# A two-layer decoder trunk on eight cores: sixteen first landing places, sums inside the last tile, edge columns masked, remainders on GpSimd

## The chip, the cores and the metric

The kernel runs on all eight cores of one Trainium2 chip. Each core computes 130 of the 1024 output tokens and reads for itself whatever it needs; the cores exchange nothing. The metric is the device time of the slowest core in microseconds (us).

## The reference

x is (1024, 1024), c a conditioning vector. The width is 1024, the channel mixer has 2816 channels.

```python
c_act = silu(c)
for l in range(2):
    sh_m, sc_m, gt_m, sh_f, sc_f, gt_f = split(c_act @ ada_w[l] + ada_b[l], 6)
    h = rmsnorm(x, norm_g[l, 0]) * (1 + sc_m) + sh_m
    # layer 0: retention (4 heads, rotary q and k, gated by silu(g)); layer 1: windowed attention
    y = retention(h) if l == 0 else swa_sink_attention(h, k_band, v_band)
    x = x + (1 + gt_m) * rmsnorm(y, norm_g[l, 1])
    h = rmsnorm(x, norm_g[l, 2]) * (1 + sc_f) + sh_f
    y = conv_ffn(h)        # up, causal conv of width 3, silu(gate) * val, down
    x = x + (1 + gt_f) * rmsnorm(y, norm_g[l, 3])
    if l == 0:
        k_band, v_band = shared_kv(x, kv_norm_g, kv_shift, kv_scale, kv_w)
```

## The kernel before

**Precision.** Every product is made in a format that takes fewer passes than float32, from a rounded part and a remainder: `three` issues weights high x tokens high, high x low and low x high. So each weight tile that lands is split: ScalarE copies it rounded into `w_split` (`feed` of ScalarE), and VectorE, or GpSimd for the tiles in `ON_POOL`, subtracts that from the raw tile (`feed` of VectorE and GpSimd). `w_split` has three places (`NW`), so a tile can be rounded once the products of the tile three back are done. The tokens in `H` and `h2` are split alike.

**The stream.** SyncE issues one list, `STREAM`: 216 weight tiles of 512 KB (128 x 1024 float32), 8 tiles of x turned, and 112 units. A unit is a 128 x 1024 block of the transposed conditioning matrices; VectorE multiplies it by silu(c), held on all partitions in `c_row`, and sums along the row (`units`), which gives one column of `mods`. `VECTORS` has 14 vectors of 8 units, the first two being the scale and shift of the first mixer (`sc_m0`, `sh_m0`). `UNITS_BEFORE` says how many units stand ahead of which tile; VectorE takes them just before it splits that tile. `_places` gives each item a landing place: three at first, five from the third tile of x turned, seven from the first up projection. SyncE waits until the item that held the place before is used.

**The stages**, in the order of the tiles: Q (8 tiles, queries, 260 window tokens), G (16, gate, written to DRAM after silu), K (8, keys, all 1024 tokens), XT (8, weighted tokens), V (16), OUT (16, output projection of the retention, in `OUT_ORDER`), `boundary(0)`, UP0 (44), DOWN0 (22), `boundary(1)`, KV (4), Q1 (8), attention, WO (8), `boundary(2)`, UP1 (44), DOWN1 (22), `boundary(3)`. A tile for 260 tokens is 8 x 3 products. TensorE, ScalarE, VectorE and GpSimd each have their list of instructions written by hand, in order, with semaphores between them.

**The start.** c is broadcast to 128 partitions by DMA and put through silu there. x of the window is squared and its mean over the channels made on TensorE. VectorE takes all 16 units of the first two vectors, then for each of eight row tiles k: `token_tmp` (x scaled), ScalarE adds the shift and rounds (`tokens_hi`), `token_lo` takes the remainder. Then come the products of tile 0 and, after it, tile 1.

**An end of a half layer**, `boundary(end)` for end 0 to 3. Of each y tile d, ScalarE makes the squares and the gated copy (`y_take`), VectorE the product with x, and adds the tile's three rows to a running sum (`fold`; tiles 0 to 6 are folded). `y_means` on TensorE then sums the folded rows and those of tile 7 over the channels (`column_sums`, one column each). VectorE reads the means, GpSimd takes the root, TensorE spreads it over the partitions (`root_spread`, with `keep_clock` products around it), VectorE scales y, adds it to x and scales x for the next layer (`scaled`). At end 0 tokens before the sequence must be zero: `shifted` adds `valid` times the shift over all 260 columns on VectorE, ScalarE rounds and GpSimd takes the remainder. At ends 1 and 2 ScalarE adds the shift and rounds, and `shifted` on VectorE takes the remainder. `first_pieces` makes the products of the next two weight tiles as each row tile is ready.

**The last head.** Each head of the retention is centered, divided by its deviation and gated; for head 3 this falls into the first OUT tiles: `center` at 0, `deviation` at 2, `normal` at 3, `gated_lo` at 4.

## Time and profile before

| | |
|---|---|
| median of three runs | 1007.87 us (1007.82 to 1008.9) |
| the profiled execution | 1011.49 us |
| its span, core 0 (slowest) | 1009.7 us; the cores lie from 992.8 to 1009.7 |
| granted clock, core 0 | mean 0.934 |
| busy, core 0 | PE 879.1, VectorE (DVE) 728.8, ScalarE (ACT) 445.8, GpSimd (POOL) 201.2 us |
| DMA | 192.86 MB, mean 191 GB/s |

A row of the timeline gives the start in us from the span's start, the length in us, the engine and the line of the kernel, the operation, what it writes and reads, and how many were merged; in brackets stands how long the engine was idle before it and which instruction ended that. PE is TensorE, PEld its weight loads. The granted clock is a share of full speed: 1.00 is 2.4 GHz, 0.50 is 1.2 GHz. The DMA share is the mean busy share of the 16 DMA engines.

### The profile page before, as it was taken

The numbers are of one execution on the slowest core, as the hardware profiler recorded it, in microseconds if no ns is written. First come the engines' busy times: TensorE is split into PE (matmuls) and PEld (weight loads), VectorE is DVE, ScalarE is ACT, GpSimd is POOL, SyncE is SP. The second block draws the span as 40 slices with busy tenths as digits, with TensorE's granted clock in tenths as the row PEclk, the third lists the DMA queues.
The fourth block names the chain that finished last, engine by engine and source line by source line (L and its number), as shares of the span: only waits on it lengthen the run. The fifth ranks groups of instructions, "written<-read, shape, count | busy, mean of one in ns | idle before, by whom it ended". The sixth has DMA issues, their size and how long they took to land.

```text
span 1009.7 us, 16044 instructions; the slowest of 8 cores (992.8 to 1009.7 us)
## 1 busy us (share of the span) xinstructions
PE 879.1 (87%) x6338; PEld 812.5 (80%) x6338; DVE 728.8 (72%) x1159; ACT 445.8 (44%) x815; POOL 201.2 (20%) x144
## 2 busy tenths in 40 slices
PE   2189889999999989988879999999888787999896
PEld 1068788887899989988869999989776365999885
DVE  3655465877758788976778887786688537899755
ACT  1144451222312223333526666635365434899652
POOL 0000000000000002211147767612000000355422
PEclk9589999999999999998989999999898567999899
DMA  8786764454278889868707676788334014687760
GB/s 237 240 261 176 195 194 111 130 166 125 85 206 268 258 274 287 269 195 263 230 21 224 229 231 236 228 270 295 105 125 138 9 44 124 197 260 264 238 210 23
DMA packets 58914, 192.86 MB, mean 191 GB/s; under 512 B 6101, under 2 KB 13655, under 8 KB 58583
## 3 DMA queue, kind: packets, MB, share of 16 engines
q1 hardware_dynamic: 48384, 176.18, 55.4%
q10 hardware_dynamic: 10455, 15.65, 6.0%
q8 instruction: 50, 0.82, 0.4%
q14 instruction: 25, 0.20, 0.1%
HBM read 188.08 MB, written 3.73 MB: 190 GB/s over the span
## 4 chain that ended last, share of the span: by engine, by line
PE 34%; DVE 31%; DMA 17%; issue 8%; ACT 7%; POOL 3%; ACTq 0%; DVEq 0%; POOLq 0%
DMA raw<-in_stream 15%; DVE w_split L1249 10%; PE ps L427 8%; PE ps L428 8%; PE ps L429 8%; DVE raw L1232 5%; ACT w_split L882 4%; PE ps L842 2%; DMA x_keys<-in_x 2%; PE ps L785 1%; DVE conv L1675 1%; PE ps L666 1%; PE ps L433 1%; DVE squares L1525 1%; POOL w_split L1810 1%
## 5 line engine op out<-in xcount | busy, mean ns | idle before, releaser
L1249 DVE TENSOR_TENSOR w_split<-raw,w_split 128x1024 fp32r<-128x1024 f32 x194 | 249.1, 1288 | 98.2 <-ACT w_split L882 96.9
L882 ACT ACTIVATE w_split<-raw 128x1024 fp32r<-128x1024 f32 x224 | 234.4, 1052 | 141.1 <-DMA raw<-in_stream 86.1
L427 PE MATMUL ps<-tokens,w_split 128*128 128x260 f32 (+1 forms) x448 | 145.8, 326 | 35.0 <-DVE w_split L1249 29.8
L1232 DVE SCALAR_TENSOR_TENSOR raw<-raw,c_row 128x1024 f32<-128x1024 f32 x112 | 142.7, 1284 | 40.6 <-DMA raw<-in_stream 40.3
L1810 POOL TENSOR_TENSOR w_split<-raw,w_split 128x1024 fp32r<-128x1024 f32 x30 | 73.6, 2453 | 420.1 <-ACT w_split L882 420.0
L429 PE MATMUL ps<-tokens,w_split 128*128 128x260 f32 (+1 forms) x448 | 143.0, 319 | 0.0
L428 PE MATMUL ps<-tokens,w_split 128*128 128x260 f32 (+1 forms) x448 | 142.5, 318 | 0.0
L427 PEld LDWEIGHTS ps<-tokens,w_split 128*128 128x128 f32 x448 | 86.3, 193 | 44.4 <-DVE w_split L1249 32.8
L427 PE MATMUL ps<-h_layer,w_split 128*128 128x260 f32 x384 | 109.6, 285 | 9.6 <-POOL h_layer L1828 4.9
L428 PE MATMUL ps<-h_layer,w_split 128*128 128x260 f32 x384 | 108.5, 283 | 0.0
L429 PE MATMUL ps<-h_layer,w_split 128*128 128x260 f32 x384 | 108.5, 283 | 0.0
L428 PEld LDWEIGHTS ps<-tokens,w_split 128*128 128x128 f32 x448 | 86.6, 193 | 5.9
L429 PEld LDWEIGHTS ps<-tokens,w_split 128*128 128x128 f32 x448 | 86.4, 193 | 5.3
L433 PE MATMUL ps<-h_layer,w_split 128*128 128x260 f32 x352 | 88.5, 292 | 2.2 <-DVE h_layer L1610 1.3
L434 PE MATMUL ps<-h_layer,w_split 128*128 128x260 f32 x352 | 86.9, 284 | 0.0
L427 PEld LDWEIGHTS ps<-h_layer,w_split 128*128 128x128 f32 x384 | 72.3, 188 | 12.5 <-issue 4.5
L427 PE MATMUL ps<-scores,w_split 128*128 128x260 f32 (+1 forms) x256 | 73.5, 287 | 6.3 <-DVE w_split L1249 6.3
L1836 POOL TENSOR_TENSOR conv<-conv 128x260 f32<-128x260 f32 (+1 forms) x44 | 62.8, 1427 | 54.0 <-DVE conv L1676 54.0
L428 PE MATMUL ps<-scores,w_split 128*128 128x260 f32 (+1 forms) x256 | 72.8, 284 | 0.0
L429 PE MATMUL ps<-scores,w_split 128*128 128x260 f32 (+1 forms) x256 | 72.7, 284 | 0.0
L429 PEld LDWEIGHTS ps<-h_layer,w_split 128*128 128x128 f32 x384 | 72.3, 188 | 0.0
L428 PEld LDWEIGHTS ps<-h_layer,w_split 128*128 128x128 f32 x384 | 72.2, 188 | 0.0
(210 smaller groups left out, 2025.4 us busy)
## 6 DMA issues: line engine op xcount, KB each, us to landing
raw<-in_stream SPq DMA_DIRECT2D x328, 512.0 KB, 5.1
raw<-in_xt SPq DMA_DIRECT2D x8, 512.0 KB, 5.5
x_keys<-in_x ACTq DMA_DIRECT2D x2, 1528.0 KB, 12.0
gs_dram<-spare ACTq DMA_DIRECT2D x16, 130.0 KB, 3.8
silu_g<-gs_dram ACTq DMA_DIRECT2D x1, 2080.0 KB, 11.2
x_keys<-in_x ACTq DMA_DIRECT2D x1, 1040.0 KB, 15.4
qtab<-in_qtab ACTq DMA_DIRECT2D x1, 1040.0 KB, 9.8
bias_dram<-bias_row ACTq DMA_DIRECT2D x1, 1040.0 KB, 13.1
```

The lines of the kernel that those rows point to most:

```text
L427: pe.matmul(o, wh, xh, start=first, stop=False)
L428: pe.matmul(o, wh, xl, start=False, stop=False)
L429: return pe.matmul(o, wl, xh, start=False, stop=last)
L433: pe.matmul(o, wh, x, start=first, stop=False)
L434: return pe.matmul(o, wl, x, start=False, stop=last)
L666: pe.matmul(bank(5)[:, 0:3 * P], ident, tab[:, 0:3 * P], start=True, stop=True)
L842: last = pe.matmul(bank(4 + b)[HD * half:HD * half + HD, 0:W], vtok[0:rows, j, b, P * t + HD * half:P * t + HD * half + HD], pT[0:rows, g ...
L882: act.activation(w_r[:, m % NW, 0, :], landed(act, PLACE[m]), ACT.Copy).then_inc(w_hi, 1)
L1232: v.scalar_tensor_tensor(r, r, 1.0, c_row, ALU.mult, ALU.mult, accum_out=mods[:, u:u + 1]).then_inc(unit_used, 1)
L1249: v.tensor_tensor(w_r[:, m % NW, 1, :], landed(v, PLACE[m]), w_r[:, m % NW, 0, :].bitcast(F32), ALU.subtract).then_inc(raw_used, 1)
L1810: gp.tensor_tensor(w_r[:, m % NW, 1, :], landed(gp, PLACE[m]), w_r[:, m % NW, 0, :].bitcast(F32), ALU.subtract).then_inc(raw_used_pool, 1)
L1836: gp.tensor_tensor(m, m, conv[:, f % 2, 0, 0:n_tok], ALU.mult).then_inc(f_mul, 1)
```

## The change

The stream and the places. The first eight units stand ahead of Q0, the next eight behind Q1. Each of these 16 lands in a place of its own inside `H`, which is not written yet. The weights have five places until G12, three until XT2, then as before. Units leave UP0 (11), and there are 3 ahead of XT2, 7 in OUT (5 before), 16 in DOWN0 (12) and 2 in WO.

```diff
-UNITS_BEFORE = {N_Q: 2 * KT, N_V: 11}
+FIRST = 2
+UNITS_BEFORE = {N_Q: KT, N_Q + FIRST: KT, N_V: 11}
...
+UNITS_BEFORE[N_XT + 2] = 3
...
-for _i in range(5):
-    UNITS_BEFORE[N_OUT + _i + 3] = 1
-for _i in range(11):
-    UNITS_BEFORE[N_UP0 + 4 * _i + 1] = 1
-for _i in range(12):
+for _i in range(7):
+    UNITS_BEFORE[N_OUT + _i + 7] = 1
+for _i in range(16):
     UNITS_BEFORE[N_DOWN0 + 1 + _i] = 1
+for _i in range(2):
+    UNITS_BEFORE[N_WO + 5 + _i] = 1
...
-PLACES = [(PLACE[N_UP0], 7), (PLACE[N_XT + 2], 5), (0, 3)]
+KTAB_PLACES = (3, 7)
+UNIT_PLACES = 8
+N_KTAB = N_G + 12
+PLACES = [(PLACE[N_UP0], range(7)), (PLACE[N_XT + 2], range(5)), (PLACE[N_KTAB], range(3)), (0, (0, 1, 2, 3, 7))]
...
-        n = next(b for start, b in PLACES if i >= start)
-
-        r = min(range(n), key=lambda r: last[r] + 8 * (STREAM[last[r]][0] == "tokens") if r in last else -1)
+        if STREAM[i][0] == "unit" and STREAM[i][1] < 2 * KT:
+            made.append((UNIT_PLACES + STREAM[i][1], 0, None))
+            continue
+        those = next(b for start, b in PLACES if i >= start)
+
+        r = min(those, key=lambda r: last[r] + 8 * (STREAM[last[r]][0] == "tokens") if r in last else -1)
...
+            sp.dma_start(x_k[:, :, PRIOR:S], x_d[:, :, PRIOR:S]).then_inc(x_in[0], 16)
             for i in range(len(STREAM)):
                 place, before, earlier = RAW[i]
                 if earlier is not None:
                     used(sp, earlier)
-                elif place in (3, 4):
+                if i >= PLACE[N_XT + 2] and place in (3, 4):
                     sp.wait_ge(k_lo, 2 * RH)
-                elif place >= 5:
+                elif place in (5, 6) and earlier is None:
                     sp.wait_ge(r_mul, RH)
                 sp.dma_start(raw_places[place], pieces[i]).then_inc(raw_in[place], 16)
+                if i == 3:
+                    sp.dma_start(cols, cols_d).then_inc(tabs_in, 16)
+                if i == 5:
+                    sp.dma_start(pos, pos_d).then_inc(tabs_in, 16)
```

The start. Only one row of c is loaded; silu is applied to it, TensorE spreads it over the partitions and ScalarE copies it out. x of the window is asked for first, on SyncE's queue. After eight units VectorE multiplies the window by the root; then for each k it takes unit 8 + k, ScalarE scales, shifts and rounds (`window_hi`, two passes), VectorE takes the remainder, and TensorE makes the products of tiles 0 and 1 with row tile k. The matmul of the bias row moves behind tile 3; the key table is loaded at G12 instead of after the queries' second squares, once the tiles in its place are used.

```diff
-            for n in range(N_Q, N_G):
+            ws = [w_ready(N_Q + i) for i in range(FIRST)]
+            pe.wait_ge(c_ready, 1)
+            for k in range(KT):
+                pe.wait_ge(hw_lo, k + 1)
+                for i, (wh, wl) in enumerate(ws):
+                    last = three(bank(i)[:, 0:W], wh[:, k, :], wl[:, k, :], H[:, k, PRIOR:S],
+                                 H[:, k, S + PRIOR:2 * S], k == 0, k == KT - 1)
+                    if k == KT - 1:
+                        last.then_inc(w_done, 1)
+            for n in range(N_Q + FIRST, N_G):
...
-            act.dma_start(c_row, c_d.to_broadcast([P, D])).then_inc(c_in, 16)
-            act.dma_start(x_k[:, :, PRIOR:S], x_d[:, :, PRIOR:S]).then_inc(x_in[0], 16)
-            act.dma_start(tab[:, 0:T_MASK], tab_d[:, 0:T_MASK]).then_inc(tabs_in, 16)
-            act.dma_start(cols, cols_d).then_inc(tabs_in, 16)
-            act.dma_start(pos, pos_d).then_inc(tabs_in, 16)
-            act.wait_ge(ones_set, 1)
+            act.dma_start(c_row[0:1, :], c_d).then_inc(c_in, 16)
+            act.dma_start(tab[:, 0:T_MASK], tab_d[:, 0:T_MASK]).then_inc(tab_in, 16)
+            act.wait_ge(c_in, 16)
+            act.activation(c_row[0:1, :], c_row[0:1, :], ACT.Silu).then_inc(c_silu, 1)
+            act.wait_ge(c_spread, 1)
+            act.activation(c_row, bank(0, 2), ACT.Copy).then_inc(c_ready, 1)
+            act.wait_ge(x_in[0], 16)
+            act.activation(sq_w, x_k[:, :, PRIOR:S], ACT.Square).then_inc(sq_done, 1)
...
+                act.wait_ge(sh_set, k + 1)
+                act.wait_ge(xr_done, k + 1)
+                if k >= 4:
+                    act.wait_ge(hw_lo, k - 3)
+                act.activation(hw_tmp[:, k % 4, :], sq_w[:, k, :], ACT.Identity, scale=amul[:, k:k + 1],
+                               bias=mods[:, MOD["sh_m0"] + k:MOD["sh_m0"] + k + 1]).then_inc(hw_tmp_out, 1)
+                act.wait_ge(hw_tmp_out, k + 1)
+                act.activation(H[:, k, PRIOR:S], hw_tmp[:, k % 4, :], ACT.Copy).then_inc(hw_hi, 1)
...
+                if f == N_KTAB - N_G:
+                    for i in KTAB_USERS:
+                        used(act, i)
+                    act.dma_start(ktab, ktab_d).then_inc(ktab_in, 16)
...
-            units(9)
+            units(2)
+            v.wait_ge(tabs_in, 32)
+            used(v, STREAM.index(("unit", KT - 1)))
+            link(v.tensor_tensor(mods[:, 0:KT], mods[:, 0:KT], cols[:, C_ADAB:C_ADAB + KT], ALU.add))
...
+            for half in range(2):
+                ks = slice(4 * half, 4 * half + 4)
+                v.tensor_tensor(sq_w[:, ks, :], x_k[:, ks, PRIOR:S], bank(6)[:, 0:W].unsqueeze(1).to_broadcast([P, 4, W]),
+                                ALU.mult).then_inc(xr_done, 4)
+
+            def window_lo(k):
+                v.wait_ge(hw_hi, k + 1)
+                v.tensor_tensor(H[:, k, S + PRIOR:2 * S], hw_tmp[:, k % 4, :], H[:, k, PRIOR:S].bitcast(F32),
+                                ALU.subtract).then_inc(hw_lo, 1)
+
+            for k in range(KT + 1):
+                if k < KT:
+                    u = KT + k
+                    units(1)
+                    used(v, STREAM.index(("unit", u)))
+                    v.tensor_tensor(mods[:, u:u + 1], mods[:, u:u + 1], cols[:, C_ADAB + u:C_ADAB + u + 1],
+                                    ALU.add).then_inc(sh_set, 1)
+                if k == 0:
+                    feed(N_Q + FIRST - 1)
+                if k > 0:
+                    window_lo(k - 1)
```

The sums. Tiles 0 to 5 are folded; tile 6 is summed on its own (`next_sums`). The folded sums and those of tile 6 are taken inside the last tile of the projection; `last_sums` has what is left. `fold` moves ahead of the `feed` of its turn in OUT, DOWN0 and DOWN1 (for tiles 5 and 6 one turn earlier too) and WO.

```diff
-            def y_means(end):
+            def folded_sums(end):
+
+                parts = ENDS[end][3] // QB
+                pe.wait_ge(sums_set, end + 1)
+                for q in ((0,) if end == 3 else (0, 1, 2)):
+                    column_sums(q, sums[:, q, 0], parts, start=q < 2)
+
+            def next_sums(end):
+
+                parts = ENDS[end][3] // QB
+                pe.wait_ge(y_out, KT * end + KT - 1)
+                if end < 3:
+                    pe.wait_ge(xy_set, 2 * end + 1)
+                for q in ((0,) if end == 3 else (0, 1, 2)):
+                    column_sums(q, sums[:, q, KT - 2], parts)
...
+                    if i == 15 and j == 2:
+                        folded_sums(0)
+                    if i == 15 and j == 6:
+                        next_sums(0)
...
-                y_means(end)
+                    if d == KT - 1 and f == FT - 4:
+                        pe.wait_ge(y_out, KT * end + KT - 1)
+                        folded_sums(end)
+                        next_sums(end)
+                last_sums(end)
...
                         xy.then_inc(xy_set, 1)
                     else:
                         link(xy)
-                if 0 < d < KT - 1:
+                if 0 < d < KT - 2:
                     qs = slice(0, 1 if end == 3 else 3)
                     add = v.tensor_tensor(sums[:, qs, 0, 0:n_tok], sums[:, qs, 0, 0:n_tok], sums[:, qs, d, 0:n_tok], ALU.add)
-                    if d == KT - 2:
+                    if d == KT - 3:
...
-                    feed(n_down + i + 2)
-                    while folded < KT - 1 and FT * folded + FT - 1 < KT * (i - 1):
+                    while folded < KT - 1 and FT * folded + FT - 1 < KT * (i - (0 if folded > 4 else 1)):
                         fold(end, folded)
                         folded += 1
+                    feed(n_down + i + 2)
```

The ends. At end 0 `unshift` holds minus the shift where a token isn't valid, for the two first columns of each half of the window; it is added to the scaled x there, and ScalarE adds the whole shift. At all ends ScalarE writes the rounded copy and then the shifted value itself, and GpSimd takes the remainder (`layer_lo`); VectorE keeps only those of the query layer (`hq_lo`).

```diff
-                        if masked:
-                            act.activation(dst[:, k, 0:n], tmp[:, k, 0:n], ACT.Copy).then_inc(h_hi, 1)
+                        sh = mods[:, MOD[shift] + k:MOD[shift] + k + 1]
+                        hi = act.activation(dst[:, k, 0:n], tmp[:, k, 0:n], ACT.Identity, bias=sh)
+                        if i == 1:
+                            hi.then_inc(h_hi, 1)
                         else:
-                            m = MOD[shift] + k
-                            act.activation(dst[:, k, 0:n], tmp[:, k, 0:n], ACT.Identity, bias=mods[:, m:m + 1]).then_inc(h_hi, 1)
+                            act.activation(tmp[:, k, 0:n], tmp[:, k, 0:n], ACT.Identity, bias=sh).then_inc(h_hi, 1)
...
-                        if masked:
-                            first[k] = mark(ins)
-                        else:
+                        if not masked:
                             ins.then_inc(h_tmp, 1)
+                        elif k % 2 == 1:
+                            link(ins)
+                            ks = slice(k - 1, k + 1)
+                            edge = tmp[:, ks, 0:2 * P].rearrange("p k (a c) -> p k a c", a=2)[:, :, :, 0:2]
+                            v.tensor_tensor(edge, edge, unshift[:, ks], ALU.add).then_inc(h_tmp, 2)
...
-                        if masked:
-                            v.wait_ge(vector_own, first[k])
-                            v.scalar_tensor_tensor(tmp[:, k, 0:n], valid, sh, tmp[:, k, 0:n], ALU.mult,
-                                                   ALU.add).then_inc(h_tmp, 1)
-                        else:
-                            v.wait_ge(h_hi, H_BEFORE[end] + KT * i + k + 1)
-                            v.scalar_tensor_tensor(dst[:, k, n:2 * n], tmp[:, k, 0:n], sh, dst[:, k, 0:n].bitcast(F32),
-                                                   ALU.add, ALU.subtract).then_inc(h_lo, 1)
...
-            for k in range(KT):
-                gp.wait_ge(h_hi, k + 1)
-                gp.tensor_tensor(h2[:, k, W:2 * W], yg[:, k, 0:W], h2[:, k, 0:W].bitcast(F32), ALU.subtract).then_inc(h_lo, 1)
+            def layer_lo(h0, n):
+
+                for k in range(KT):
+                    gp.wait_ge(h_hi, h0 + k + 1)
+                    gp.tensor_tensor(h2[:, k, n:2 * n], yg[:, k, 0:n], h2[:, k, 0:n].bitcast(F32),
+                                     ALU.subtract).then_inc(h_lo, 1)
```

The last head. `center(3)` stands ahead of the loop and TensorE's `head_mean(3)` ahead of tile 0; the square is at tile 0, `deviation` at 1, `normal` at 2; `gated_lo` stays at 4.

## Rows read from the trace of the kernel before

**Rows 1.** The page, busy time by engine: us, share of the span, instructions.
```profile
PE 879.1 (87%) x6338; PEld 812.5 (80%) x6338; DVE 728.8 (72%) x1159; ACT 445.8 (44%) x815; POOL 201.2 (20%) x144
```

**Rows 2.** Busy time by stage, then TensorE's granted clock, DMA share, GB/s.
```profile
0.00:58.00 58.00, 13.53 (x51) 10.23 (x52) 29.82 (x60) 10.61 (x15) 1.32 (x6) 0.76 0.82 241
...
498.00:530.00 32.00, 21.61 (x135) 17.83 (x134) 23.37 (x46) 9.18 (x18) 12.25 (x12) 0.84 0.20 66
530.00:648.00 118.00, 117.90 (x980) 117.90 (x981) 95.09 (x135) 76.35 (x122) 83.20 (x53) 1.00 0.70 228
648.00:717.00 69.00, 65.22 (x534) 64.10 (x533) 49.20 (x60) 31.82 (x47) 15.93 (x8) 1.00 0.85 268
...
821.00:844.00 23.00, 17.59 (x129) 17.38 (x129) 16.62 (x30) 16.03 (x40) 0.00 (x0) 0.87 0.52 150
```

**Rows 3.** Waits of SyncE, 0 to 60 us: total, times, longest.
```profile
SPq L417 <- DVE raw L1232: 38.8, 16, 12.4
```

**Rows 4.** Timeline, start to 113 us: start, length, instruction, count, idle before.
```profile
44.78 1.23 DVE L1232 SCALAR_TENSOR_TENSOR raw<-raw,c_row 128x1024 f32<-128x1024 f32 x1
...
50.15 0.58 PE L427 MATMUL ps<-tokens,w_split 128*128 128x260 f32 x1 [20.54 <-DVE w_split L1249]
...
62.83 0.28 PE L429 MATMUL ps<-tokens,w_split 128*128 128x260 f32 x1
...
112.21 0.49 PE L427 MATMUL ps<-tokens,w_split 128*128 128x260 f32 x1 [4.59 <-DVE w_split L1249]
```

**Rows 5.** Busy time from 10 to 20 and 30 to 40 us.
```profile
10.00:20.00 10.00, 1.32 (x3) 1.15 (x4) 3.54 (x7) 4.28 (x3) 0.00 (x0) 1.00 0.99 291
...
30.00:40.00 10.00, 0.00 (x0) 0.00 (x0) 5.86 (x10) 0.00 (x0) 0.00 (x0) 0.50 0.76 220
```

**Rows 6.** DMA issues, 0 to 160 us: count, KB each, median us to landing.
```profile
bias_dram<-bias_row ACTq DMA_DIRECT2D x1, 1040.0 KB, 13.1
```

**Rows 7.** Timeline of TensorE in the output projection.
```profile
453.03 0.39 PE L427 MATMUL ps<-gated,w_split 128*128 128x260 f32 x1 [1.61 <-POOL w_split L1810]
...
467.50 0.56 PE L427 MATMUL ps<-gated,w_split 128*128 128x260 f32 x1 [3.61 <-DVE gated L1487]
```

**Rows 8.** Groups by line, 467 to 498 us: busy, mean ns, idle before.
```profile
L1249 DVE TENSOR_TENSOR w_split<-raw,w_split 128x1024 fp32r<-128x1024 f32 x7 | 8.6, 1225 | 10.2 <-ACT w_split L882 10.2
```

**Rows 9.** Timeline around the end of layer part 0.
```profile
491.73 3.09 DVE L1525 TENSOR_TENSOR squares<-squares 128x780 f32<-128x780 f32 x1
...
500.21 0.97 DVE L1525 TENSOR_TENSOR squares<-squares 128x780 f32<-128x780 f32 x1
...
502.70 5.44 PE L672 MATMUL ps<-tab,squares 128*65 128x1 f32 x48 [4.64 <-DVE squares L1525]
...
506.42 0.16 DVE L1549 TENSOR_SCALAR small<-ps 65x4 f32<-65x4 f32 x1 [3.77 <-PE ps L672]
...
514.57 0.88 DVE L1606 SCALAR_TENSOR_TENSOR y_gated<-pos,mods,y_gated 128x260 f32<-128x260 f32 x2
...
515.59 1.77 POOL L1828 TENSOR_TENSOR h_layer<-y_gated,h_layer 128x260 fp32r<-128x260 f32 x2 [5.59 <-ACT h_layer L1072]
...
521.11 4.24 POOL L1828 TENSOR_TENSOR h_layer<-y_gated,h_layer 128x260 fp32r<-128x260 f32 x4 [0.82 <-ACT h_layer L1072]
```

**Rows 10.** Timeline of TensorE in the first down projection.
```profile
671.91 0.39 PE L427 MATMUL ps<-gated_ffn,w_split 128*128 128x260 f32 x1 [1.33 <-POOL w_split L1810]
```

**Rows 11.** Timeline around end 1.
```profile
718.00 3.81 PE L672 MATMUL ps<-tab,squares 128*65 128x1 f32 x48 [0.87 <-DVE squares L1525]
...
720.09 0.16 DVE L1549 TENSOR_SCALAR small<-ps 65x4 f32<-65x4 f32 x1 [2.15 <-PE ps L672]
...
746.46 0.36 PE L433 MATMUL ps<-h_queries,w_split 128*128 128x260 f32 x1 [1.26 <-issue]
```

**Rows 12.** Timeline around end 2.
```profile
844.00 2.97 PE L672 MATMUL ps<-tab,squares 128*65 128x1 f32 x24 [5.41 <-DVE squares L1525]
...
845.95 0.16 DVE L1549 TENSOR_SCALAR small<-ps 65x2 f32<-65x2 f32 x1 [2.01 <-PE ps L672]
```

184 lines of the change are left out of this document (88 added, 96 removed).

## The prediction, made before the changed kernel was run

> **What bounds the kernel now.** I read the busy line of the page first, then a table by stage, then the timeline of each stretch in which TensorE is idle. TensorE is busy 87% of the span, VectorE 72% [rows 1]. So a saving counts only where TensorE stands still or works slowly, and the stage table [rows 2] shows where. In 530 to 648 us (first up projection) it is busy 117.9 of 118.0 us with 980 recorded products, 0.120 us each, so 2.9 us for a weight tile of 24: nothing moved out of that stage can help it. From 0 to 58 us it is busy 13.5 us, from 498 to 530 us 21.6 of 32. These holes and the short waits in the output projection are what the change can win. The sum is made against the profiled execution (1011.5 us, span 1009.7 on core 0); it lies 3.6 us above the median of 1007.87, and I carry that difference through.
>
> **Start: landing places, order of the stream, window first.** Now 16 vector units (512 KB each) come before the first weight, through three landing places. SyncE waits 38.8 us for VectorE's units before it may issue [rows 3]; the last unit is used at 44.78 us, the first projection product starts at 50.15, and the 48th, the last of the second tile, at 62.83 [rows 4]. Meanwhile DMA is not full: share 0.76 and 220 GB/s from 30 to 40 us, against 0.99 and 291 GB/s from 10 to 20, when much was queued [rows 5]. After the change the 16 units have a place each and five weight tiles too, so 21 transfers and the window of x are issued without any wait. Bytes up to the sixteenth unit: 18 x 0.524 MB (16 units, two weights) = 9.4, window of x 1.06, small tables 0.6, the query table 1.06, together 12.2 MB. At 291 GB/s this is 42 us, plus some 2 us before the first byte moves: 44 to 45 us. That is where unit 15 is used today as well, but today only the units are there by then, and the weights and their splits still follow. In the new order the two tiles are split beforehand, and their products run behind the units, one row tile k after the other. VectorE's part per k is 1.23 (unit) + 0.08 for the sum it reads out, an addition of some 0.17 and a remainder of 0.44 us (the 260-wide instruction of [rows 9]), near 1.95 us with the handovers. It starts when unit 8 is in (near 31 us by the same rate) and two splits are made (1.23 each): 34 + 8 x 1.95 = 50, and one more group of products, 50.5 us. Against 63: 12.5 us gained. TensorE is at the half clock for part of this, as today (granted 0.50 from 30 to 40 us [rows 5]).
>
> From there the stages are TensorE's own. Tiles 2 to 7 and the sums of squares cost what they cost now; I take 2 us of new waiting for the second half of the keys, which is now wanted earlier than it may be there (1040 KB took 13.1 us beside the stream [rows 6], so up to 6). The matmul of the bias row moves behind tile 3 and is hidden. In the gate projections TensorE waits 4.59 us at 112.21 us [rows 4], because the bias table's write (1040 KB, 13.1 us [rows 6]) holds up a stream with three places. With five places two more tiles are there: 3.5 us of it goes. The key table now loads at gate tile 12, four tiles (12 us) ahead of its use; its 1 MB is hidden, with 1 us for the three places that are left from there. Sum for the start: -12.5 + 2 - 3.5 + 1 = **-13 us**; bounds -6 and -19.
>
> **Output projection.** TensorE waits 1.61 us at 453.03 for a GpSimd split, and 3.61 us at 467.50 for the remainder of the last head [rows 7]. Centering before the loop, and deviation and normal one tile earlier each, bring that remainder some 5 us forward; both waits go: **-5 us** (bounds 0, -6). It is then the GpSimd root, queued behind a split, that comes last, at 0.5 us. Seven units here instead of five fall on tiles whose splits wait for ScalarE anyway: VectorE is idle 10.2 us before seven splits, 1.5 us each [rows 8]; nothing.
>
> **End of layer part 0.** The column sums start at 502.70, having waited 4.64 us since the last product (498.06) for the folding, and the mean is read at 506.42 [rows 9], 8.4 us after that product. Now 24 of the sums (48 passes, near 0.065 us each beside products) are taken inside the last tile: 3.1 us added to TensorE. Behind the last product only a square (0.4) and four sums (0.5) remain, so the mean is read 1.0 us after it. 3.1 + 1.0 - 8.4 = -4.3 us. The mask: for every two tiles VectorE saves the 0.88 us of shifting [rows 9] and pays 0.2 us on the edge columns. ScalarE makes a second pass, about as long as VectorE's 0.44. GpSimd's remainder (two in 1.77 us, 0.89 each, and four in 4.24 beside VectorE, 1.06 each [rows 9]) sets the pace: 8 x 0.95 = 7.6 us instead of the 9 to 10 that VectorE takes: -2.2 us. Together **-6.5 us** (bounds -3 and -9).
>
> **First down projection.** Eleven units leave the up projection (worth nothing, above), twelve become sixteen here, where DMA is busy 0.85 of the whole stage [rows 2] and TensorE already waits 1.33 us behind a late landing [rows 10]. Four more units are 4 x 1.8 us of transfer at 291 GB/s; the seven places cover some two thirds: **+2.5 us** (bounds 0, +7).
>
> **End 1.** Here the sums start only 0.87 us after the last product (717.13) and the mean is read at 720.09 [rows 11], 3.0 us after it. The 3.1 us of sums inside the last tile save only 2 behind it: +1.1. The remainders go from VectorE (0.44 us) to GpSimd (0.89, behind a second pass on ScalarE): first product 0.4 us later, the eight tiles a little quicker, and VectorE is free 3.5 us earlier for the query layer, whose first product is at 746.46 [rows 11]. Net **-1.5 us** (bounds -4, +3).
>
> **Attention output and end 2.** Two units enter a stretch in which VectorE is busy 16.6 of 23 us [rows 2], most of its rest ahead of the first tile: 2 x 1.23 less a little slack, +2.1 us. The sums start 5.41 us after the last product and the mean is read at 845.95 [rows 12]; the last folding and two thirds of the sums fall away from that chain: -2.9. GpSimd's remainders at half the width: -1.7. **-2.5 us** (bounds -6, +2). The last down projection and the last end only change their order: 0 (+-1).
>
> **Sum:** -13 - 5 - 6.5 + 2.5 - 1.5 - 2.5 = -26 us, so 985.5 for such an execution, **982 us** for the median.
>
> **A rule that speaks against it.** VectorE's sum of three squares took 3.09 us at 491.73, where a split runs on GpSimd, and 0.97 at 500.21 [rows 9]: beside GpSimd it pays.
>
> The Trainium skill (SBUF — State Buffer, the rules on the shared port pair) says that a VectorE instruction with two SBUF inputs and a GpSimd one that reads SBUF exclude each other for their whole length. By that rule the trace agrees, and it speaks against the sixteen new remainders on GpSimd; it is rival (a), with the time worked out there.
>
> **The rivals.**
> (a) The lock. Each remainder on GpSimd (16 new at ends 1 and 2, eight at end 0 that come faster) can meet VectorE's sums into x or a split, 0.7 to 1.2 us long; two or three collisions an end at 0.8 us, on the engine that sets the pace: +2 us an end, and the mask's gain is gone: 982 + 6 = 988 us. For it: 1.06 against 0.89 us [rows 9]. Against: half of VectorE's work there reads PSUM. 0.15.
> (b) The start gives little: the bytes are the same and the rate stays at the 241 GB/s of 0 to 58 us [rows 2]. Then 12.2 MB take 51 us, the second tile ends at 56: 7 instead of 12.5 gained, and the keys, sent among the units, delay the weights by 3 more: 990 us. For it: eight cores read at once. Against: 291 GB/s was reached with the same eight. 0.17.
> (c) More than forecast: VectorE keeps up with the units, the full clock is back sooner, and the small waits of the gate stage go as well: 971 us. 0.12.
> (d) Slower. The foldings now stand ahead of the split on VectorE, which waits there for ScalarE's copy: some 27 tiles in the output, down and attention-output projections. Without slack each costs TensorE 0.44 + 0.97 = 1.4 us (0.8 at half width): 14 x 1.4 + 13 x 0.8 = 30 us, which turns -26 into +4: 1012 us. It decides from the point where a split ends less than 1.4 us ahead of its products. Against it: the 1.5 us of idle before each split [rows 8]; for it: at the attention output the splits come just in time. 0.04.
> (e) The change does only its small parts, because the early landings wait for something I did not see (the tables queued behind units, say): the whole start falls away and the down projection takes its +7: 1000 us or more. 0.03.
> The forecast itself, 974 to 986: 0.49.
>
> **How the numbers follow.** The likeliest gives 982. All the bounds together would be far wider than what they do at once; the range reaches from (c) to past (b), 968 to 995 us, and leaves out (d), (e) and the tails. A measurement tells 0.2% (2 us) from no change. Slower by more: 0.04 from (d), 0.01 from (e); within: 0.01 from (e); faster: the rest, 0.94.
>
> **What would show it.** Start: first projection product near 34 us, second tile done near 50, first key product near 137 instead of 150; DMA share over 0.9 from 10 to 45 us. Output: no wait over 1 us at tile 6. End 0: mean read 1 us after the last product. Down projection: waits on DMA in the second half of the stage. Ends 1 and 2: GpSimd remainders 0.9 us apart; over 1.2 us is (a). Attention output: two waits of about 1 us behind the units. If the up projection (118 us) changes in length, or TensorE waits behind foldings, my reading of what bounds these stages is wrong.

## The result, and the profile of the changed kernel

The changed kernel takes 1016.33 us (median of six runs) against 1008.38 us for the kernel before on the same chip. The ratio is 1.0057, with a 95% interval of 1.0036 to 1.0078 (it leaves disturbed runs out, so it is not the quotient of the two medians): slower by 0.6%, where 2.6% faster was forecast. The profiled execution took 1017.16 us, its span is 1015.4 us on core 5. TensorE is busy 900.0 us of it, against 879.1 [rows 1]. From the page:

```profile
PE 900.0 (89%) x6406; PEld 825.8 (81%) x6406; DVE 715.1 (70%) x1139; ACT 459.2 (45%) x848; POOL 187.4 (18%) x160
```

To see where the time went I measured stage by stage, on all eight cores of each profiled execution, when the last product of a tile ends, and took the median of the eight lengths of each stage. "First h product" is the first one that reads the scaled rows behind an end.

| stretch | before | changed | difference | forecast |
|---|---|---|---|---|
| start to end of query tile 1 | 62.3 | 50.3 | -12 | -12.5 |
| query tile 1 to first key squares product | 7.0 | 14.7 | +7.7 | +2, with the next row |
| key squares to query tile 7 | 22.0 | 24.1 | +2.1 | |
| query tile 7 to gate tile 15 | 60.8 | 56.0 | -4.8 | -3.5 |
| gate tile 15 to key tile 7 | 105.9 | 105.9 | 0 | +1 |
| key tile 7 to value tile 0 | 113.7 | 125.1 | +11.4 | 0 |
| value tiles to output tile 6 | 92.5 | 85.4 | -7.1 | -5 |
| output tiles 7 to 15 | 26.0 | 36.6 | +10.6 | +3.1 (sums inside) |
| output tile 15 to first h product | 18.9 | 12.0 | -6.9 | -9.6 |
| first down projection | 67.2 | 71.1 | +3.9 | +5.6 (2.5, and 3.1 of sums) |
| its end to first h product | 12.4 | 11.0 | -1.4 | -4.6, with all of end 1 |
| attention output, tiles 1 to 7 | 13.9 | 20.4 | +6.5 | +2.1 |
| its end to up tile 2 of layer part 1 | 23.3 | 17.4 | -5.9 | -4.6 |

Three stretches hold the loss: the key squares (+9.8), the token tiles (+11.4) and output tiles 7 to 15 (+10.6); the attention output adds 6.5.

**Start.** Busy time by stretch: us, each engine, granted clock, DMA share and GB/s; then VectorE's, TensorE's and ScalarE's timeline (start, length, instruction, count, idle before).

```profile
0.00:58.00 58.00, 28.29 (x132) 21.32 (x132) 35.83 (x74) 19.48 (x27) 1.32 (x6) 0.85 0.93 291
10.00:20.00 10.00, 3.00 (x7) 2.46 (x8) 3.24 (x5) 1.94 (x1) 0.00 (x0) 1.00 1.00 307
30.00:40.00 10.00, 1.20 (x5) 1.23 (x6) 9.67 (x19) 4.14 (x6) 0.00 (x0) 0.50 0.99 336
```

```profile
38.23 0.42 DVE L1374 TENSOR_TENSOR tokens<-spare,tokens 128x260 fp32r<-128x260 f32 x1
...
39.91 0.42 DVE L1374 TENSOR_TENSOR tokens<-spare,tokens 128x260 fp32r<-128x260 f32 x1
```

```profile
38.80 0.56 PE L447 MATMUL ps<-tokens,w_split 128*128 128x260 f32 x1 [9.39 <-DVE tokens L1374]
...
67.47 7.71 PE L516 MATMUL ps<-key_squares,tab 128*128 128x384 f32 x16 [9.22 <-ACT key_squares L977]
```

```profile
64.65 2.76 ACT L977 ACTIVATE key_squares<-x_keys 128x3072 f32<-128x3072 f32 x1 [8.64 <-DMA x_keys<-in_x]
```

DMA is full, 336 GB/s from 30 to 40 us where it was 220 [rows 5]; the first product starts at 38.80 instead of 50.15 [rows 4]. VectorE takes 1.68 us for each row tile (38.23 to 39.91). Then TensorE stands 9.22 us (7.5 in the median of the cores): ScalarE waited 8.64 us for the first half of the keys.

When TensorE goes on, its granted clock is at the lower level, and the 16 recorded products of this half take 7.71 us. The first row is the changed kernel from 65 to 70 us, the second the same products in the kernel before:

```profile
65.00:70.00 5.00, 2.53 (x4) 1.51 (x5) 1.29 (x2) 5.00 (x6) 0.00 (x0) 0.50 0.18 71
```

```profile
70.40 5.43 PE L493 MATMUL ps<-key_squares,tab 128*128 128x384 f32 x16 [0.76 <-ACT key_squares L919]
```

Behind the second half of the keys TensorE does not wait. So the +2.1 us of the table's third row are this clock (7.71 less 5.43 is 2.3 us), not a transfer.

**Token tiles.** SyncE's waits from 240 to 300 us (total, times, longest), the busy times from 247 to 277 us, SyncE's timeline there, and TensorE at value tile 0:

```profile
SPq L433 <- DVE raw L1299: 59.4, 9, 31.4
```

```profile
247.00:277.00 30.00, 27.68 (x189) 26.11 (x188) 22.14 (x43) 10.72 (x22) 0.00 (x0) 0.94 0.24 82
```

```profile
245.29 37.68 SPq L433 DMA_DIRECT2D raw<-in_stream  x3
283.41 0.33 SPq L433 DMA_DIRECT2D raw<-in_xt  x1
...
373.98 0.59 PE L447 MATMUL ps<-tokens,w_split 128*128 128x260 f32 x1 [6.86 <-DVE tokens L1497]
```

The three units put ahead of token tile 2 take 37.68 us to issue, since two of the three places hold token tiles 0 and 1 and the stretch with five places begins only behind them. Token tile 2 is issued at 283.41, and DMA is busy 0.24 of the time meanwhile. Over the eight cores the wait at value tile 0 is 6.9 to 9.1 us, in the kernel before 1.1 to 1.7. Value tile 0 then runs at the lower clock, its 24 products 0.22 us apart instead of 0.12, which is 2.3 us of the 11.4:

```profile
374.00:379.00 5.00, 5.00 (x23) 5.00 (x24) 2.28 (x2) 1.06 (x1) 0.00 (x0) 0.50 1.00 354
```

**Output projection.** ScalarE's waits from 440 to 500 us, its two longest, TensorE behind them, and a VectorE product in the same stretch:

```profile
ACT w_split L937 <- DMA raw<-in_stream: 14.7, 6, 5.3
```

```profile
474.50 1.06 ACT L937 ACTIVATE w_split<-raw 128x1024 fp32r<-128x1024 f32 x1 [5.29 <-DMA raw<-in_stream]
...
485.12 1.06 ACT L937 ACTIVATE w_split<-raw 128x1024 fp32r<-128x1024 f32 x1 [4.50 <-DMA raw<-in_stream]
```

```profile
476.87 0.39 PE L447 MATMUL ps<-gated,w_split 128*128 128x260 f32 x1 [3.11 <-DVE w_split L1316]
```

```profile
493.71 2.63 DVE L1594 TENSOR_TENSOR squares<-x_window,y_gated 128x260 f32<-128x260 f32 x1
```

The waits at tile 6 of [rows 7] are gone; in their place the weight tiles land late, 14.7 us of ScalarE's waiting. The same view of the kernel before has 1.1 us. Behind the wait of 3.11 us the granted clock falls too; it is 0.83 in the mean from 475 to 485 us, some 1.5 us of TensorE's time:

```profile
475.00:485.00 10.00, 8.13 (x55) 8.13 (x56) 7.75 (x10) 3.70 (x6) 3.26 (x1) 0.83 0.78 275
```

**Ends.** End 0, with sums inside tile 15 (498.87 and 501.85) and behind it, the mean read and GpSimd's remainders; then end 1; then the attention output:

```profile
498.87 1.58 PE L705 MATMUL ps<-tab,squares 128*65 128x1 f32 x24 [0.85 <-DVE squares L1601]
...
501.85 1.53 PE L705 MATMUL ps<-tab,squares 128*65 128x1 f32 x24
...
505.34 0.16 DVE L1625 TENSOR_SCALAR small<-ps 65x4 f32<-65x4 f32 x1 [3.92 <-PE ps L705]
...
520.48 3.88 POOL L1899 TENSOR_TENSOR h_layer<-y_gated,h_layer 128x260 fp32r<-128x260 f32 x4 [1.06 <-ACT y_gated L1140]
```

```profile
716.95 2.95 PE L705 MATMUL ps<-tab,squares 128*65 128x1 f32 x48
```

```profile
737.46 3.88 POOL L1899 TENSOR_TENSOR h_layer<-y_gated,h_layer 128x260 fp32r<-128x260 f32 x4 [0.25 <-ACT y_gated L1140]
```

```profile
840.40 0.39 PE L453 MATMUL ps<-attn_out,w_split 128*128 128x260 f32 x1 [1.54 <-DVE w_split L1316]
...
845.93 0.87 PE L705 MATMUL ps<-tab,squares 128*65 128x1 f32 x12 [1.80 <-DVE squares L1601]
```

The sums inside cost 1.58 + 1.53 = 3.1 us, and the mean is read 1.1 us after the last product (504.2; 1.5 us in the median of the cores), both as forecast. GpSimd's remainders are 3.88 / 4 = 0.97 us each at ends 0 and 1. From the read of the mean to the end of up tile 1 it takes 21.6 us in the median of the cores, and 20.2 before.

At end 2 only the sums of the folded tiles stand inside the last tile; those of tile 6 are behind it, so 24 passes follow the last product, as before [rows 12].

### The profile page after: what moved, and what is told of

It is laid out like the page before. It is cut to its first block, busy times and chain, and to the rows that moved or that the text cites. A ratio compares the mean times of both kernels' runs of the same rounds, so it can differ in the third digit from the quotient of the medians.

```text
span 1015.4 us, 16306 instructions; the slowest of 8 cores (998.5 to 1015.4 us)
## 1 busy us (share of the span) xinstructions
PE 900.0 (89%) x6406; PEld 825.8 (81%) x6406; DVE 715.1 (70%) x1139; ACT 459.2 (45%) x848; POOL 187.4 (18%) x160
## 4 chain that ended last, share of the span: by engine, by line
PE 42%; DVE 26%; DMA 17%; issue 7%; ACT 6%; POOL 2%; SPq 1%; ACTq 0%; DVEq 0%; POOLq 0%
DMA raw<-in_stream 11%; PE ps L447 10%; PE ps L449 9%; PE ps L448 9%; DVE w_split L1316 9%; DVE raw L1299 4%; ACT w_split L937 3%; PE ps L453 2%; PE ps L454 2%; DMA x_keys<-in_x 2%; PE ps L894 2%; DMA raw_first<-in_stream 2%; PE ps L699 2%; PE ps L837 1%; DMA gs_dram<-spare 1%
## 5 line engine op out<-in xcount | busy, mean ns | idle before, releaser
L447 PE MATMUL ps<-tokens,w_split 128*128 128x260 f32 (+1 forms) x448 | 148.6, 332 | 24.2 <-DVE tokens L1374 11.2
L1879 POOL TENSOR_TENSOR w_split<-raw,w_split 128x1024 fp32r<-128x1024 f32 x30 | 76.1, 2535 | 419.5 <-ACT w_split L937 419.4
L1299 DVE SCALAR_TENSOR_TENSOR raw<-raw,c_row 128x1024 f32<-128x1024 f32 x96 | 128.6, 1348 | 29.6 <-DMA raw<-in_stream 29.2
L449 PE MATMUL ps<-tokens,w_split 128*128 128x260 f32 (+1 forms) x448 | 144.8, 323 | 0.0
L448 PE MATMUL ps<-tokens,w_split 128*128 128x260 f32 (+1 forms) x448 | 144.3, 322 | 0.0
L447 PEld LDWEIGHTS ps<-tokens,w_split 128*128 128x128 f32 x448 | 88.4, 197 | 34.6 <-issue 10.1
L448 PEld LDWEIGHTS ps<-tokens,w_split 128*128 128x128 f32 x448 | 88.7, 198 | 5.9
L449 PEld LDWEIGHTS ps<-tokens,w_split 128*128 128x128 f32 x448 | 88.3, 197 | 5.3
L447 PEld LDWEIGHTS ps<-h_layer,w_split 128*128 128x128 f32 x384 | 73.1, 190 | 11.4 <-POOL h_layer L1899 6.0
L449 PEld LDWEIGHTS ps<-h_layer,w_split 128*128 128x128 f32 x384 | 73.0, 190 | 0.0
L448 PEld LDWEIGHTS ps<-h_layer,w_split 128*128 128x128 f32 x384 | 72.9, 190 | 0.0
L453 PEld LDWEIGHTS ps<-h_layer,w_split 128*128 128x128 f32 x352 | 66.2, 188 | 3.5 <-DVE w_split L1316 1.3
## 6 DMA issues: line engine op xcount, KB each, us to landing
qtab<-in_qtab ACTq DMA_DIRECT2D x1, 1040.0 KB, 10.8
```

Of the source, the lines that this page charges most:

```text
L447: pe.matmul(o, wh, xh, start=first, stop=False)
L448: pe.matmul(o, wh, xl, start=False, stop=False)
L449: return pe.matmul(o, wl, xh, start=False, stop=last)
L453: pe.matmul(o, wh, x, start=first, stop=False)
L1299: v.scalar_tensor_tensor(r, r, 1.0, c_row, ALU.mult, ALU.mult, accum_out=mods[:, u:u + 1]).then_inc(unit_used, 1)
L1879: gp.tensor_tensor(w_r[:, m % NW, 1, :], landed(gp, PLACE[m]), w_r[:, m % NW, 0, :].bitcast(F32), ALU.subtract).then_inc(raw_used_pool, 1)
```

## The experiments

Ratios are against the kernel before on the same chip, each with its 95% interval. Stage lengths are the medians over eight cores, as in the table. All edits are to the changed kernel unless said otherwise.

**The earlier switch to five places.**

```diff
-PLACES = [..., (PLACE[N_XT + 2], range(5)), ...]
+PLACES = [..., (PLACE[N_XT + 2] - 3, range(5)), ...]
...
-                if i >= PLACE[N_XT + 2] and place in (3, 4):
+                if i >= PLACE[N_XT + 2] - 3 and place in (3, 4):
```

> The changed kernel, with one difference: the stretch with five landing places begins at the first of the three vector units that now stand ahead of the third token tile, not at that tile. Theory A (place rotation): in the changed kernel these three units go one by one through the single free place of three, and the third token tile is issued at 276 to 283 us instead of 260 to 267; 42 items behind it then land at the rate of DMA, so the first value tile waits 8.5 us. With the earlier switch that tile is issued about 12 us earlier and the time falls by 6 to 9 us, to about 0.998 of the kernel before. Rival B (bytes): three units more (1.5 MB) stand ahead of the first value tile whatever the places are, and 45 items at 1.95 us set its landing from the moment the places are free; the time falls by under 3 us, ratio 1.003 to 1.006.

1.0032 (1.0008 to 1.0056). From key tile 7 to value tile 0: 122.0 us instead of 125.1, before 113.7. So the rotation through one place is 3 us of the 11; the rest stays, nearer to B. VectorE takes the first of the three units at 269.98, though it was idle 2.50 us before its first remainder of a token tile, and TensorE at value tile 0 still waits:

```profile
259.23 0.49 DVE L1497 SCALAR_TENSOR_TENSOR tokens<-ps,small,tokens 128x259 fp32r<-128x259 f32 x1 [2.50 <-ACT tokens L1031]
...
269.98 1.22 DVE L1299 SCALAR_TENSOR_TENSOR raw<-raw,c_row 128x1024 f32<-128x1024 f32 x1
```

```profile
366.28 0.58 PE L447 MATMUL ps<-tokens,w_split 128*128 128x260 f32 x1 [8.27 <-DVE tokens L1497]
```

**Later units back.**

```diff
-UNITS_BEFORE[N_XT + 2] = 3
...
-for _i in range(7):
-    UNITS_BEFORE[N_OUT + _i + 7] = 1
-for _i in range(16):
+for _i in range(5):
+    UNITS_BEFORE[N_OUT + _i + 3] = 1
+for _i in range(11):
+    UNITS_BEFORE[N_UP0 + 4 * _i + 1] = 1
+for _i in range(12):
     UNITS_BEFORE[N_DOWN0 + 1 + _i] = 1
-for _i in range(2):
-    UNITS_BEFORE[N_WO + 5 + _i] = 1
```

> The changed kernel with its later vector units where they were before (none ahead of the third token tile, five at output tiles 3 to 7, eleven in the up projection, twelve in the down projection, none in the attention output); the start with its 16 places, the folding and the ends stay changed. Theory A (the later places of the units lose the gain): token tiles to first value tile -8.5 us, output tiles 7 to 15 -6 us, attention output -5 us, down projection 0 to -1: 18 to 20 us less, ratio 0.985 to 0.988. Rival B (the foldings ahead of the splits, not the units, hold the output and attention-output tiles): only the 8.5 us at the value tiles come back, ratio 0.997. Rival C (DMA at its limit whatever the order): under 4 us, ratio over 1.001.

994.32 us, 0.9848 (0.9816 to 0.9881): theory A. Key tile 7 to value tile 0 takes 113.6 us (-11.5), output tiles 3 to 15 44.3 instead of 49.8 (-5.5), attention output 16.5 instead of 20.4 (-3.9), down projection 70.8 instead of 71.1, up projection 115.5 as ever, with eleven units in it or none. Value tile 0 (this core's wait is the longest of the eight, their median is 1.2 us) and ScalarE's waits from 440 to 500 us:

```profile
366.06 0.58 PE L446 MATMUL ps<-tokens,w_split 128*128 128x260 f32 x1 [3.56 <-DVE tokens L1496]
```

```profile
ACT w_split L936 <- DMA raw<-in_stream: 5.6, 3, 3.6
```

**Key squares one pair of query tiles later.**

```diff
-                if n in (3, 5):
-                    key_squares(n // 2 - 1)
-                if n == 7:
-                    root_columns(...)
+                if n in (5, 7):
+                    key_squares(n // 2 - 2)
...
+                if f == 0:
+                    root_columns(...)
```

ScalarE's `key_squares(0)` and `(1)` move behind `query_hi(1)` and `query_hi(2)`.

> The changed kernel with the key squares' sums one pair of query tiles later on TensorE and ScalarE (behind tiles 5 and 7 instead of 3 and 5). Nothing is moved in the stream of transfers. Theory A (only this wait stands in TensorE's way): the keys' halves land at 59 to 70 us, query tiles 4 to 7 are there by 52 to 62 us, so the wait of 8 us ahead of the squares goes and 6 to 8 us of the time with it: ratio 0.998 to 1.000, seventh query tile done near 82 instead of 89 us. Rival B (the start is bound by bytes): the wait turns up again ahead of a later tile, or the root of the keys, now later, holds the gate tiles: under 2 us, ratio 1.004 to 1.006.

1.0007 (0.9984 to 1.0030), some 5 us less than the changed kernel. Query tile 7 ends 12.9 us sooner after tile 3 (19.2 instead of 32.1), but 5.3 us of that is the second half's squares, now behind it: query tile 7 to gate tile 3 takes 21.3 us instead of 15.2. Net 6.8 us at gate tile 3: theory A.

**Foldings of the output projection behind the splits.**

```diff
+                feed(N_OUT + i + 2)
                 if i > 0 and OUT_ORDER[i - 1][1] == 1:
                     fold(0, OUT_ORDER[i - 1][0])
-                feed(N_OUT + i + 2)
```

> The changed kernel with the foldings of the output projection behind VectorE's split of the same step, as they were before, instead of ahead of it; units and all else stay. Theory A (late landings hold output tiles 7 to 15, because seven units stand among them): the order on VectorE matters little: 0 to 2 us less, ratio 1.004 to 1.006. Rival B (the foldings ahead of the splits hold the tiles): 5 to 7 us less, ratio 0.999 to 1.001. Rival C: the sums inside the last tile then wait for the last folding: up to 2 us more, 1.008.

1.0148 (1.0105 to 1.0192), 9 us more than the changed kernel; output tiles 7 to 15 take 41.6 us instead of 36.6, and the medians of the eight spans differ by the same 5 us (1011.8 and 1006.9). Rival C had the direction, with at most 2 us: TensorE waits 3.4 us at the first sums inside tile 15 instead of 0.85. It was tried again with the units back, below.

**Seven output units, earlier** (`N_OUT + _i + 3` for `+ 7`).

> The changed kernel, with its seven units of the output projection ahead of tiles 3 to 9 instead of 7 to 13; nothing else. Between the end of the changed kernel's tile 6 and of its tile 15 lie 36.6 us against 26.0 before and 29.4 with five units at 3 to 7. Theory A (it is the place: the late tiles read the landing places that units have just held, while VectorE also folds): tiles 6 to 15 take 30 to 32 us, 3 to 6 us less in all, ratio 1.000 to 1.003. Rival B (it is the number: seven transfers of 512 KB that the stage cannot carry beside its sixteen tiles): the wait moves forward but stays, under 2 us, ratio 1.004 to 1.006.

1.0053 (1.0010 to 1.0095). Tiles 7 to 15 take 33.3 us, but tiles 3 to 6 14.8 instead of 13.2: together 48.1 against 49.8. Not decided between place and number; the last run below does that.

**Units back and squares later together**; the spread of the keys' root moves from gate tile 1 to 2.

> The kernel of the experiment with the later units back in their old places, and with the key squares one pair of tiles later; the spread of the keys' root then comes behind gate tile 2 instead of 1, so that it does not hold gate tile 2. Theory A (both losses stand on TensorE's path and add up): the start gains 8 to 10 us of the waits for keys and root, so 984 to 988 us, ratio 0.976 to 0.979. Rival B (what is won early is lost again at the value tiles, which are paced by the stream of transfers): the key and token stages only wait longer for their units; 0.983 to 0.985 as without it.

0.9798 (0.9780 to 0.9815), 3 to 4 us better at gate tile 15 (141.2 against 145.1) and still at value tile 0 (363.9, 365.8). The early gain is half what A said, since gate tile 3 still ended 20.0 us after query tile 7.

**Sums behind the last product.** On the version with the units back, at ends 0, 1 and 3:

```diff
-                    if i == 15 and j == 2:
-                        folded_sums(0)
-                    if i == 15 and j == 6:
-                        next_sums(0)
...
+            folded_sums(0)
+            next_sums(0)
             last_sums(0)
```

> The kernel with the later units back in their old places, but with the column sums of the folded tiles and of the last tile but one behind the last product again at ends 0, 1 and 3 (one fold fewer is summed than before the change, all else as in the changed kernel). Theory A (as in the prediction: 3.1 us of sums inside the last tile save some 5.4 us behind it at end 0 and only 2 at end 1): end 0 is 2 us longer, end 1 1 us shorter, end 3 0.5 to 1 shorter, ratio 0.985 to 0.986, no measurable change. Rival B (inside the tile the sums are hidden by nothing and cost all of what they save): 0.982 or less.

0.9797 (0.9783 to 0.9811), against 0.9848 on another chip; the stages say how much of that is this edit. Output tiles 7 to 15 take 2.6 us less, tile 15 to the first h product 1.7 more; at end 1 it is 2.7 less and 2.6 more. So the sums inside a tile give nothing: behind the last product they cost 0.9 us less at end 0 and 0.1 less at end 1. That is rival B, if not by its whole price, and the medians of the eight spans agree (985.4 us, and 985.9 with the sums inside). End 0, the 72 sums and the read of the mean:

```profile
481.87 5.48 PE L704 MATMUL ps<-tab,squares 128*65 128x1 f32 x72
```

```profile
485.63 0.16 DVE L1621 TENSOR_SCALAR small<-ps 65x4 f32<-65x4 f32 x1 [2.30 <-PE ps L704]
```

The mean is read 3.8 us after the sums begin, and these begin at once behind the last product. The 4.64 us of waiting in [rows 9] are gone without any sum inside the tile. Two things could do that, the foldings ahead of the splits and the one folding fewer; no run has only one of them.

**Three units taken earlier by VectorE**, on the version with the earlier switch:

```diff
             weighted_lo(0, 0)
+            units(1)
             weighted_lo(0, 1)
+            units(2)
```

> The kernel of the experiment with the earlier switch to five places, with VectorE taking the three units ahead of the third token tile at its first two remainders, some 8 us earlier, where it is idle 2.5 and 2.4 us. Theory A (with the places free sooner the transfers start sooner: the third token tile is issued near 263 instead of 272 us and everything behind it lands 6 to 8 us earlier): first value tile 6 to 8 us earlier, ratio 0.995 to 0.998. Rival B (45 transfers at 2.0 us each are paced by DMA, and what sets the start is not VectorE): under 2 us, 1.001 to 1.005.

0.9960 (0.9946 to 0.9974): theory A. Key tile 7 to value tile 0 takes 115.3 us, against 122.0 with the switch alone and 125.1 in the changed kernel. The wait at value tile 0:

```profile
367.47 0.39 PE L447 MATMUL ps<-tokens,w_split 128*128 128x260 f32 x1 [2.37 <-DVE tokens L1497]
```

**The version the runs pointed to.** Units back, sums behind, squares later; `root_columns` stays behind query tile 7, the spread comes behind gate tile 2, and VectorE splits gate tiles 1 and 2 first:

```diff
                 if h == 2:
+                    feed(N_G + 2)
                     v.wait_ge(st_used, 3)
```

> The version that the runs so far point to: later units in their old places, column sums behind the last product at ends 0, 1 and 3, key squares one pair of query tiles later; VectorE splits gate tiles 1 and 2 before it waits for the squares, and the root's columns stay behind query tile 7 while its spread comes behind gate tile 2. In the earlier run with the squares moved, gate tile 3 ended 20.0 us after query tile 7 instead of 15.2, since VectorE stood at the squares with gate tile 1 unsplit. Theory A (that was the rest of the loss): the gate tiles follow without a gap, gate tile 15 ends near 138 us instead of 141, and the sum is 975 to 983 us for a kernel before of 1008: ratio 0.968 to 0.975. Rival B: the squares' sums (5.3 us each) and the landings of gate tiles bound the start, and it gives no more than the earlier run: 0.979 to 0.981.

985.4 us, 0.9759 (0.9716 to 0.9802): faster than both kernels. Gate tile 15 still ends at 140.7 us, so theory A missed. Query tile 7 to gate tile 3 takes 22.2 us, but the loss is ahead of gate tile 0: 5.3 us of squares, then 1.10 us in which TensorE waits for the row that VectorE reads from them, the root's columns, and gate tile 0 at the lower clock. Gate tiles 0, 1 and 2 then end 2.85 us apart. VectorE, TensorE, and the busy times from 86.5 to 89.5 us:

```profile
84.06 1.01 DVE L1426 TENSOR_SCALAR key_row<-ps 1x384 f32<-1x384 f32 x2 [2.85 <-PE ps L515]
```

```profile
85.13 1.61 PE L467 MATMUL ps<-tab,key_row 1*128 1x1 f32 x12 [1.10 <-DVE key_row L1426]
```

```profile
86.50:89.50 3.00, 3.00 (x15) 2.98 (x15) 1.43 (x5) 0.73 (x2) 0.94 (x1) 0.50 0.26 37
```

**Layer remainders of ends 1 and 2 on VectorE again**, on the version with the units back:

```diff
-                        if i == 1:
+                        if i == 1 or end > 0:
                             hi.then_inc(h_hi, 1)
...
+                        if end > 0:
+                            shifted(2 * p)
+                            shifted(2 * p + 1)
...
-            layer_lo(H_BEFORE[1], W)
-            layer_lo(H_BEFORE[2], OWN)
```

> The kernel with the later units in their old places, but with the layer remainders of ends 1 and 2 on VectorE again and without ScalarE's second pass there; end 0 stays as changed. Theory A (the prediction's: at end 1 GpSimd's remainder costs 0.4 us at the first tile and saves some 3 us of VectorE for the query layer, at end 2 it saves 1.7 us): 1 to 3 us longer, the two ends and the tiles behind them, ratio 0.986 to 0.988. Rival B (the lock between VectorE and GpSimd takes the gain, as in the prediction's rival (a)): no difference or up to 3 us shorter, 0.981 to 0.985.

0.9851 (0.9823 to 0.9879). End 1 to the first h product takes 11.6 instead of 10.9 us, the tiles behind it 15.1 instead of 15.5, the first tiles behind end 2 7.8 instead of 7.1. GpSimd's remainders gain 0.3 and 0.7 us, less than A's 1 to 3, and lose nothing.

**Three places until query tile 7**, on the version with the units back (`(PLACE[N_Q + 7], (0, 1, 2, 3, 7)), (0, range(3))`):

> The kernel with the later units in their old places, but with three landing places instead of five for the weights until query tile 7 is issued. The keys' first half is issued at 46 us and lands at 60 to 65 us, while query tiles 5 to 7 and gate tiles 0 and 1, wanted only from 68 us on, land from 56 to 67. Theory A (the weights loaded ahead take the keys' share of DMA): the half lands 4 to 6 us earlier and the wait ahead of the squares shrinks from 8 to 3 us; ratio 0.980 to 0.982. Rival B (1.5 MB take this long on their own queue whatever stands beside them): no change of the landing, 0.984 to 0.986. Rival C (the weights are then late themselves): up to 4 us longer, 0.989.

0.9832 (0.9800 to 0.9864). The first half of the keys is issued at 44.0 and lands at 54.8 us, 10.8 later; in the changed kernel 45.1 and 62.5, 17.4 later (differences of the medians over the cores). TensorE's wait ahead of its squares is 0.2 us in the median instead of 7.5: theory A. But the second half, issued at 53.3 (54.4 in the changed kernel), lands at 70.3 (68.4), and query tiles 6 and 7 now wait for its squares: query tile 5 to 7 takes 18.0 us instead of 10.9. Net 3 us, by the stages; the ratio alone does not part this run from the version with the units back. Bytes by queue from 44 to 50 us on core 2 (q10 is ScalarE's, q1 SyncE's: packets, MB, share), first of the changed kernel, then of this one:

```profile
q10 hardware_dynamic: 161, 1.10, 54.1%
q1 hardware_dynamic: 258, 0.92, 46.8%
```

```profile
q10 hardware_dynamic: 427, 1.71, 93.7%
q1 hardware_dynamic: 28, 0.09, 4.0%
```

The weights loaded ahead took 0.92 of 2.02 MB; without them 1.71 MB went to the query table and the keys.

**Foldings behind the splits, with the units back.**

> The kernel with the later units in their old places and the foldings of the output projection behind VectorE's splits. With the changed kernel's units the same edit cost some 5 us between output tiles 6 and 15. Theory A (the order matters since the sums inside the last tile need the foldings in time, whatever the units): 3 to 5 us longer, ratio 0.988 to 0.990. Rival B (it mattered only since the splits were late behind the units; with slack the order is free): under 1 us, 0.984 to 0.986.

0.9893 (0.9847 to 0.9939). Tiles 7 to 15 take 33.5 us instead of 29.4: theory A. TensorE's sums inside tile 15 now wait, 1.59 us ahead of the first group and about as long inside the second (2.74 us for 24 passes that take 1.5 elsewhere), and then the clock is at the lower level:

```profile
486.10 1.58 PE L704 MATMUL ps<-tab,squares 128*65 128x1 f32 x24 [1.59 <-DVE squares L1600]
...
489.80 2.74 PE L704 MATMUL ps<-tab,squares 128*65 128x1 f32 x24
```

```profile
490.00:495.00 5.00, 4.52 (x36) 4.22 (x34) 0.00 (x0) 0.91 (x3) 0.00 (x0) 0.50 0.32 102
```

**The units' new places alone, on the kernel before.**

> The kernel before with one part of the change alone: the later vector units in the change's places (three ahead of the third token tile, seven at output tiles 7 to 13, none in the up projection, sixteen in the down projection, two in the attention output). Theory A (the units' new places cost what they cost whatever else is changed): value tile 0 some 11 us later, output tiles 7 to 15 some 5 us longer, attention output 3 to 4: ratio 1.017 to 1.022. Rival B (they cost only beside foldings that stand ahead of the splits): only the 11 us ahead of the value tiles, 1.009 to 1.012.

1.0135 (1.0103 to 1.0166), between the theories. Key tile 7 to value tile 0 takes 124.2 us (+10.5), as in the changed kernel. Output tiles 3 to 15 take 48.6 us, before 48.8: nothing. The attention output takes 15.8 (+1.9). TensorE at value tile 0, and still at the last head's remainder, as in [rows 7]:

```profile
380.32 0.59 PE L428 MATMUL ps<-tokens,w_split 128*128 128x260 f32 x1 [7.07 <-DVE tokens L1422]
```

```profile
471.84 0.56 PE L428 MATMUL ps<-gated,w_split 128*128 128x260 f32 x1 [3.61 <-DVE gated L1488]
```

**Five output units, late** (units back, but ahead of output tiles 7 to 11).

> The kernel with the later units in their old places, but its five units of the output projection ahead of tiles 7 to 11 instead of 3 to 7. Theory A (the place counts): output tiles 7 to 15 take 33 us or more instead of 29.4, ratio 0.988 to 0.990. Rival B (the number counts, and it was two units too many): 29.4 to 31 us, 0.984 to 0.986.

0.9895 (0.9844 to 0.9947): theory A. Output tiles 3 to 15 take 47.2 us. With five early it is 44.3, five late 47.2, seven early 48.1, seven late 49.8: the place costs 1.7 to 2.9 us and the two units more 2.6 to 3.8.

## Why the prediction was wrong

The forecast was -26 us, and the kernel became 5.7 us slower. The largest part of the miss is the later units: the sum has 4.6 us for their new places (2.5 and 2.1), and with the units in their old places the ratio falls by 0.021, or 21 us.

**Start, first half: the size right, in part by luck.** -12.5 was forecast up to query tile 1 and -12.0 came. The transfers no longer wait for VectorE, as forecast, and DMA moved 290 GB/s over the first 45 us on core 5, as assumed (330 from 10 to 45), so rival (b) fell. But the first product came at 38.80, not near 34: the working left out VectorE's product of the window with the root (2.38 us), and that VectorE takes one more unit ahead of the first remainder. A step then took 1.68 us instead of 1.95. The two errors cancel.

**Keys: the term of +2 us, mis-sized and put on the wrong half.** It is +9.8. The working expected a wait for the second half. TensorE waited for the first, 7.5 us in the median, and not for the second; the other 2.1 us are the lower clock behind that wait. This half is issued only 8 us earlier than before (45.1 us, before 53.4) and takes 17.4 us instead of 11.2, so it lands 2 us earlier, while query tile 1 ends 12 us earlier. The five places fill DMA meanwhile with weights that nobody takes yet: on core 5 the five that land from 55.7 to 67.3 us are rounded 9 to 22 us later. The three-places run shows it. The Trainium skill (DMA: Bandwidth & Descriptors, on queues, rings and completion order) says that each DMA engine takes packets in turn from the queue rows that have work. By that the trace agrees: 54% and 47% of the time on the two queues, 94% and 4% with the weights held back.

**Gate tiles: right**, -4.8 for -3.5, and the key table cost nothing measurable.

**Token tiles: the step that failed most.** The prediction priced no units there at all; "Tiles 2 to 7 and the sums of squares cost what they cost now" and the key table's cost were where its look at this part of the kernel ended. The three units ahead of token tile 2 cost 11.4 us. 3.1 of it is the single free place. Most of the rest is that VectorE takes them only at 270 us while DMA is mostly idle, so that three transfers more have to land behind that point, at 2 us each; and 2.3 us are value tile 0 at the lower clock. Taking the units 8 us earlier removes 6.7 us more, removing the units all of it, and adding them to the kernel before brings 10.5 there.

**Output projection: "nothing" for the two units more, wrong.** The waits at tile 6 went and brought 7.1 us, more than the 5 forecast. But going from five early units to seven late ones costs nothing on the kernel before and 5.5 us in the changed one. The likely reason, argued and not shown, is that the idle time ahead of the splits [rows 8], which was to hide the units, was left by these waits: while TensorE stood at tile 6, the transfers ran ahead. ScalarE waits 14.7 us for landings in the changed kernel, 5.6 with the units back, 1.1 before.

**End 0: right sign, wrong cause.** Both sizes given for the sums came out (3.1 us inside, mean read 1.1 us behind). But most of the 8.4 us they were set against was the wait for late foldings, and this goes without any sum inside the tile. The sums inside give 0 to -0.9 us. Output tile 15 to first h product is 6.9 us shorter, less 2.6 of sums: -4.3, not -6.5; up to up tile 3 another 1.0 is lost. All of the gain lies ahead of the read of the mean. The mask and GpSimd's remainders, -2.2 us in the sum, brought none: from that read to the end of up tile 1 it takes 1.4 us longer, and 0.4 longer with the units back. The reason stays open; GpSimd waits 1.06 us ahead of its remainders for ScalarE's second pass.

**Rival (d) did not come, and the reverse order costs more.** With the units back and the sums behind, tiles 7 to 15 take 26.8 us with the foldings ahead of the splits and 26.0 in the kernel before, so the order costs at most 0.8 us there. Put behind the splits while the sums stand inside the last tile, they cost 4 to 5 us, since then these sums wait.

**Down projection: +2.5 forecast, +0.3 measured** (71.1 with sixteen units, 70.8 with twelve; on the kernel before the units cost 0.8). **End 1:** -1.5 forecast; down projection and end together are 2.5 us longer, 0.3 of it units, so +2; GpSimd's remainders are worth 0.3. What makes up the rest was not tried apart: with the sums behind, the projection is 0.9 and the end 1.1 us longer than before. **Rival (a) fell:** 0.97 us a remainder, and no loss against VectorE's.

**Attention output: +2.1 us for two units, measured +3.9**, with tile 6 standing 1.54 us for its split. On the kernel before the same two cost 1.9. The other 2.6 us of the 6.5 are there without the units: the folded sums inside the last tile, which wait 1.80 us for the folding with and without them. The end behind it gave 5.9; together +0.6 instead of -2.5. That "two thirds of the sums fall away" there was wrong: as many passes stand behind the last product as before, and what went is the wait of 5.41 us for the folding.

**The chances.** Of the 0.05 for slower, 0.04 rested on the foldings and 0.01 on a start that brings nothing; none rested on the units in the places where they cost most. The loss came from three places where they went, which had been given no price, none and +2.1, and from the keys. The range reached to 995 us only.

## What to carry to other kernels

Price every place to which a load is moved by what is idle there after the change, not before: slack that a removed wait had left can go with it. A load ahead of an urgent one needs a place, a byte's time and an engine that takes it soon; look for the consumer's position in its own program first. Where TensorE stands for some microseconds, look at its clock behind the wait as well. And more landing places help only up to the next urgent transfer on another queue, which then shares DMA with work that nobody is waiting for.

## What the runs showed of the hardware

Core 5 loaded at 291 GB/s over the first 58 us, where the kernel before had 241 [rows 2], and at 336 from 30 to 40, while seven other cores did the same (288 to 309, and 321 to 341). A transfer of 1528 KB took 17.4 us beside a queue of weights and 10.8 us without most of them.

A wait costs more than its length: behind 9.22 us of standing TensorE's granted clock was 0.50, and 16 products took 7.71 us instead of 5.43. The same followed the waits at value tile 0 and in the output projection.

A VectorE product of 128x260 took 2.63 us at 493.71 beside GpSimd's split of a weight tile (493.25 to 496.05), and 0.42 to 0.43 alone. It is the same collision as in [rows 9].

The Trainium skill (SBUF — State Buffer, on who interferes with whom) says that the two exclude each other on a shared port pair. By that rule the trace agrees, and the whole of ends 1 and 2 shows how little it decided here: 0.3 and 0.7 us in GpSimd's favour.
